# Two-block transformer on one core: the expert stages in plain fp32, experts ordered by count on chip and run in ten passes

### Which function is being tuned?

```python
def grouped_moe(h, router_w, router_b, w_gate, w_up, w_down):
    scores = jax.nn.sigmoid(t @ router_w)           # 256 x 16
    sel = scores + router_b
    group_score = lax.top_k(sel.reshape(-1, 4, 4), 2)[0].sum(-1)
    # the best group of 4 experts for each token, then its best 2 experts
    top_w = top_s / jnp.sum(top_s, axis=-1, keepdims=True)
    for e in range(16):
        he = jax.nn.silu(t @ w_gate[e]) * (t @ w_up[e])
        y = y + combine[:, e:e + 1] * (he @ w_down[e])
```

### What does the change do?

The expert products run in plain fp32, on the weights as they land: no unit is split, and `W_HIGH`, `moe_low`, `HXL`, `GXL` and POOL's part go. The freed room makes twelve weight slots out of six (three and two in `G`, five in the ring, one each in `X` and `H`).

Experts run in ten passes (`PASSES`) by their place in an order by token count, made on chip. Places 14 and 15 are experts 0 and 4, fixed, so that the first pass and its twelve loads do not depend on the routing. Places 0 to 3, the four largest, run alone with up to 128 tokens; the others two at a time with up to 64 each: one expert on PSUM partitions 0 to 63, the other on 64 to 127, each product with 64 stationary columns and its own expert's weights moving. DVE orders the counts by a comparison of all pairs (`ORDERING`), writes the order as integers (`order`), and DVE and SP read places from it into registers; from unit 12 on a load's address comes from such a register, behind a wait for `ro_order`. Lists are made per expert of a pass, gathers per group of one or two passes, and ACT and DVE each copy every second gathered bank to `HX`.

TensorE, for each pass: gate_up of both column groups, the scatter of the pass before, a gather job, the turns, the next list turn, a gather job, the down products. The core of the diff (blank lines left out, and of removed lines all):

```diff
+N_FIXED, N_SINGLE = (0, 4), 4
+HALF_CAP = CAP // 2
+PASSES = ((14, 15), (0,), (4, 5), (1,), (6, 7), (2,), (8, 9), (3,), (10, 11), (12, 13))
+N_PASSES = len(PASSES)
+GROUPS = ((0,), (1, 2), (3, 4), (5, 6), (7, 8), (9,))
+GROUP_OF = {q: (k, m) for k, passes in enumerate(GROUPS) for m, q in enumerate(passes)}
+def per_bank(k):
+    return BANK // (CAP * len(GROUPS[k]))
+GATHERS = {-1: ((0, 0), (0, 1)), 0: ((1, 0), (1, 1), (1, 2), (1, 3)), 7: ((5, 0), (5, 1)), 8: (), 9: ()}
+for _q in range(1, 7):
+    GATHERS[_q] = tuple(((_q + 3) // 2, 2 * ((_q + 1) % 2) + _j) for _j in range(2))
+GATHER_AT = {job: _n for _n, job in enumerate(job for _q in range(-1, N_PASSES) for job in GATHERS[_q])}
+N_GATHERS = len(GATHER_AT)
+MOE_SLOTS = 12
+MOE_ORDER = [(_q, _i, _w) for _q in range(N_PASSES) for _i in range(6) for _w in range(len(PASSES[_q]))]
 MOE_AT = {unit: _p for _p, unit in enumerate(MOE_ORDER)}
+assert len(MOE_ORDER) == 6 * NE and 6 * NE % MOE_SLOTS == 0
...
+        def moe_slot(p):
+            return p % MOE_SLOTS
+        def in_halves(p):
+            return moe_slot(p) in (3, 9)
 
         def moe_landed(l, p):
 
+            return (32 if in_halves(p) else 16) * (p // MOE_SLOTS + 1 + l * (6 * NE // MOE_SLOTS))
+        def moe_tiles(p):
+            s = moe_slot(p)
+            if s == 3:
+                return X[:, :, S:2 * S]
+            if s == 9:
+                return H[:, :, S:2 * S]
+            if 4 <= s < 9:
+                return by_tile(moe_ring[:, s - 4, :])
+            return by_tile(scratch((s if s < 3 else s - 7) * UW, UW))
+        MOE_RING_TAKES = (0, 1, 2, 2, 3)
+        O_IN_TAKES = (88, 90, 91, 92)
...
+        HX = [nc.alloc_sbuf_tensor_at(f"HX{i}", [P, KT, WIDE], F32, offset=at) for i, at in enumerate((CB_at, late_at))]
+        GX = scratch(5 * UW, ET, CAP)
...
+                base = 6 * NE * l
+                rows = {}
+                for p, (q, i, w) in enumerate(MOE_ORDER):
+                    place, s = PASSES[q][w], moe_slot(p)
+                    if p >= MOE_SLOTS:
+                        sp.wait_ge(unit_done, u0 + p - MOE_SLOTS + 1)
+                    elif s < 3:
+                        sp.wait_ge(unit_done, u0 - 3)
+                    elif 4 <= s < 9:
+                        sp.wait_ge(unit_done, u0 - SLOTS + MOE_RING_TAKES[s - 4] + 1)
+                    elif s > 3:
+                        sp.wait_ge(unit_done, u0)
+                    if p == MOE_SLOTS - 1:
+                        sp.wait_ge(xn_ready, KT * (8 + 2 * l))
+                    if place >= NE - len(N_FIXED):
+                        first = base + 6 * N_FIXED[place - NE + len(N_FIXED)]
+                    else:
+                        if p == MOE_SLOTS:
+                            sp.wait_ge(ro_order, 2 * l + 2)
+                        if place not in rows:
+                            rows[place] = sp.value_load(order[0:1, 1, place:place + 1], min_val=0, max_val=6 * (NE - 1))
+                        first = rows[place] + base
+                    dst = moe_tiles(p)
                     if i < 4:
                         part = slice(i % 2 * (UW // 2), (i % 2 + 1) * (UW // 2))
+                        src = moe_w[bass.ds(first + i // 2 * 2, 2), :, part]
+                        halves = [src[f].rearrange("p (k c) -> p k c", k=KT // 2) for f in range(2)]
+                        src = src.rearrange("f p n -> p f n")
+                    else:
+                        src = source(moe_w, first + i)
+                        halves = [src[:, f * UW // 2:(f + 1) * UW // 2].rearrange("p (k c) -> p k c", k=KT // 2) for f in range(2)]
+                    if in_halves(p):
+                        for f in range(2):
+                            sp.dma_start(dst[:, 4 * f:4 * f + 4, :], halves[f]).then_inc(moe_full[s], 16)
+                        continue
+                    dst = dst.rearrange("p k c -> p (k c)")
+                    if i < 4:
+                        dst = dst.rearrange("p (f n) -> p f n", f=2)
+                    sp.dma_start(dst, src).then_inc(moe_full[s], 16)
...
+                def columns(q):
+                    return (slice(0, HALF_CAP), slice(HALF_CAP, CAP)) if len(PASSES[q]) == 2 else (slice(0, CAP),)
+                def units(q, i):
+                    found = []
+                    for w in range(len(PASSES[q])):
+                        p = MOE_AT[q, i, w]
+                        pe.wait_ge(moe_full[moe_slot(p)], moe_landed(l, p))
+                        found.append(moe_tiles(p))
+                    return found
+                def gate_up(q, g):
+                    k, m = GROUP_OF[q]
+                    if g == 0:
+                        for j in range(KT // per_bank(k)):
+                            copied(GATHER_AT[k, j])
+                    elif q == 0:
+                        pe.wait_ge(ro_listed, l + 1)
                     else:
                         pe.wait_ge(mo_placed, q0 + q + 1)
+                    for half in range(2):
+                        weights = units(q, 2 * g + half)
                         for at in range(KT // 2):
+                            d = half * KT // 2 + at
+                            for c, w in zip(columns(q), weights):
+                                last = mm(PS[c, 2 + g, :].rearrange("p (f n) -> p f n", f=2),
+                                          HX[k % 2][:, d, m * CAP + c.start:m * CAP + c.stop],
+                                          w.rearrange("p (f k) n -> p f k n", f=2)[:, :, at, :],
+                                          start=(d == 0), stop=(d == KT - 1), skip_group_check=True)
+                                if at == KT // 2 - 1:
+                                    last.then_inc(unit_done, 1)
+                def turn_products(q):
...
+                def down_part(q, h, n, weights):
+                    for f in range(2):
+                        cut = slice(4 * f + 2 * n, 4 * f + 2 * n + 2)
+                        for c, w in zip(columns(q), weights):
+                            last = mm(PS[c, n, :].rearrange("p (a n) -> p a n", a=2), GX[:, 2 * h + f, c], w[:, cut, :],
+                                      start=(h + f == 0), stop=(h + f == 2), skip_group_check=True)
+                            if f and n:
+                                last.then_inc(unit_done, 1)
+                    return last
+                def down_products(q):
+                    for job in GATHERS[q]:
+                        copied(GATHER_AT[job])
+                    pe.wait_ge(mo_gtready, q0 + q + 1)
                     for h in range(2):
+                        weights = units(q, 4 + h)
                         for n in range(2):
+                            down_part(q, h, n, weights)
...
+                gather(0, 0)
+                pe.wait_ge(ht_low, 4 * (l + 1))
+                gather(0, 1)
+                for q in range(N_PASSES):
+                    gate_up(q, 0)
+                    if q == 0:
+                        turn_list(0, 5)
+                    gate_up(q, 1)
+                    if q:
                         scatter(q - 1)
+                    jobs = GATHERS[q]
+                    for job in jobs[:1]:
+                        gather(*job)
+                    turn_products(q)
+                    if q + 1 < N_PASSES:
+                        turn_list(q + 1, 3)
+                    for i, job in enumerate(jobs[1:]):
+                        if i:
+                            copied(GATHER_AT[jobs[i - 1]])
+                        gather(*job)
+                    if q < N_PASSES - 1:
+                        down_products(q)
                 spilled = pe.value_load(over[0:1, 0:1], min_val=0, max_val=1)
+                down_last(N_PASSES - 1)
...
+                place()
+                counts, key, rank, caps = (w(i)[:, 0:NE] for i in (2, 3, 4, 5))
+                square = ORDERING.rearrange("p (a b) -> p a b", b=NE)
+                across = lambda ap: ap.unsqueeze(1).to_broadcast([P, NE, NE])
+                down = lambda ap: ap.unsqueeze(2).to_broadcast([P, NE, NE])
+                step(dve.tensor_copy(counts, PS[:, 3, 2 * NE:3 * NE]))
+                step(stt(out=key, in0=counts, scalar=float(NE), in1=tab("last"), op0=ALU.mult, op1=ALU.subtract))
+                step(tt(square, across(key), down(key), ALU.is_ge))
+                step(dve.tensor_reduce(rank, square, AX.X, ALU.add))
+                step(tt(square, across(rank), down(tab("iota")[:, 0:NE]), ALU.is_equal))
+                step(tt(square, square, across(tab("ids")), ALU.mult))
+                step(dve.tensor_reduce(w(6)[:, 0:NE], square, AX.X, ALU.add))
+                dve.tensor_copy(order[0:1, 0, :], w(6)[0:1, 0:NE]).then_inc(ro_order, 1)
+                ts(order[0:1, 1, :], w(6)[0:1, 0:NE], 6.0, None, ALU.mult).then_inc(ro_order, 1)
+                step(ts(caps, rank, N_SINGLE + 0.5, float(HALF_CAP), ALU.is_lt, ALU.mult))
+                step(ts(caps, caps, HALF_CAP + 0.5, None, ALU.add))
```

(91 more changed lines are left out.)

392 lines of the change are left out of this document (89 added, 303 removed).

### Where does the old version spend its time?

One profiled execution on the slowest core, in us unless ns is written; L12 is line 12 of the kernel. 1 busy time (PEld: TensorE's weight loads), 2 busy tenths in 40 slices (PEclk: granted clock), 3 DMA queues, 4 the chain that ended last, 5 costly groups with the idle time before them and its releaser, 6 DMA issues.

```text
span 2201.1 us, 31548 instructions
## 1 busy us (share of the span) xinstructions
PE 2129.1 (97%) x13310; PEld 1893.1 (86%) x13310; DVE 1488.7 (68%) x1594; ACT 1080.6 (49%) x1197; POOL 156.9 (7%) x48
## 2 busy tenths in 40 slices
PE   9999999998999999998999999999999899899998
PEld 7888888767999999997999889878888889788887
DVE  4896776436777777746877554767777544777775
ACT  4222232325443543445343554667667555677674
POOL 0000000000000000000000000021222000121222
PEclk9999999999999999999999999899999999999999
DMA  8676857522788678744888434488889334589895
GB/s 325 208 246 238 302 201 277 213 82 96 284 286 315 225 285 316 269 164 153 296 300 298 140 120 154 161 314 334 322 318 341 132 118 154 199 336 333 320 342 210
DMA packets 171553, 535.25 MB, mean 243 GB/s; under 512 B 11776, under 2 KB 80712, under 8 KB 147472
## 3 DMA queue, kind: packets, MB, share of 16 engines
q1 hardware_dynamic: 169728, 524.33, 66.1%
q0 software_dynamic: 944, 5.72, 0.7%
q10 hardware_dynamic: 736, 3.12, 0.4%
HBM read 532.06 MB, written 1.06 MB: 242 GB/s over the span
## 4 chain that ended last, share of the span: by engine, by line
PE 80%; DVE 9%; ACT 6%; DMA 4%; issue 2%; SPq 0%; DVEq 0%; ACTq 0%
PE PS L1017 16%; PE PS L1597 12%; PE PS L939 11%; PE PS L1089 7%; PE PS L1039 7%; PE PS L1632 7%; PE PS L978 5%; PE PS L1144 4%; DMA X<-moe_w 2%; DVE x_parts L2956 2%; ACT W_HIGH L2196 2%; PE PS L1525 1%; DVE ring_low L2456 1%; PE PS L908 1%; PE PS L836 1%
## 5 line engine op out<-in xcount | busy, mean ns | idle before, releaser
L1017 PE MATMUL PS<-h_parts,FFN_HIGH 128*128 128x256 f32 x2112 | 383.1, 284 | 2.9 <-DVE h_parts L2437 2.9
L1017 PEld LDWEIGHTS PS<-h_parts,FFN_HIGH 128*128 128x128 f32 x2112 | 329.0, 192 | 3.7 <-issue 3.4
L1017 PE MATMUL PS<-h_parts,ring_low 128*128 128x256 f32 x1056 | 298.7, 283 | 0.0
L2956 DVE TENSOR_TENSOR moe_low<-moe_ring,W_HIGH 128x2048 fp32r<-128x2048 f32 x98 | 228.5, 2336 | 76.3 <-ACT W_HIGH L2196 76.2
L2464 DVE TENSOR_TENSOR ring_low<-ring,FFN_HIGH 128x2048 fp32r<-128x2048 f32 x99 | 226.7, 2290 | 36.6 <-ACT FFN_HIGH L1860 36.3
L2495 DVE SCALAR_TENSOR_TENSOR roots<-CB,cond_rows,roots 128x1024 f32<-128x1024 f32 x186 | 238.3, 1281 | 9.0
L2196 ACT ACTIVATE W_HIGH<-moe_ring 128x2048 fp32r<-128x2048 f32 x112 | 214.2, 1914 | 58.8 <-PE PS L1597 33.1
L1860 ACT ACTIVATE FFN_HIGH<-ring 128x2048 fp32r<-128x2048 f32 x99 | 189.1, 1910 | 97.4 <-DMA ring<-down_w 87.0
L1017 PEld LDWEIGHTS PS<-h_parts,ring_low 128*128 128x128 f32 x1056 | 202.6, 192 | 0.0
L1597 PE MATMUL PS<-moe_low,HXH 128*128 128x512 f32 x504 | 199.1, 395 | 0.0
L1597 PE MATMUL PS<-W_HIGH,HXH 128*128 128x512 f32 x392 | 158.7, 405 | 2.0 <-DVE moe_low L2956 2.0
(11 more groups left out here) (398 smaller groups left out, 4899.3 us busy)
## 6 DMA issues: line engine op xcount, KB each, us to landing
moe_ring<-moe_w SPq DMA_DIRECT2D x160, 1024.0 KB, 5.4
CB<-mod_rows SPq DMA_DIRECT2D x192, 512.0 KB, 5.8
ring<-up_w SPq DMA_DIRECT2D x88, 1024.0 KB, 4.9
ring<-lin_w SPq DMA_DIRECT2D x55, 1024.0 KB, 4.8
ring<-down_w SPq DMA_DIRECT2D x43, 1024.0 KB, 5.5
X<-moe_w SPq DMA_DIRECT2D x30, 1024.0 KB, 5.7
CB<-mod_dual SPq DMA_DIRECT2D x96, 128.0 KB, 2.6
ring<-mod_w SPq DMA_DIRECT2D x8, 1024.0 KB, 8.5
```

The lines of the kernel that those rows point to most:

```text
L1017: return mm(PS[:, i % 2, h * S:(h + 1) * S], a[:, k, h * P:(h + 1) * P], b[:, k, :], start=start, stop=(k == KT - 1 and j == 2), skip_grou ...
L2956: tt(moe_low_tiles(l, p), moe_tiles(l, p), w_high_tiles(p), ALU.subtract).then_inc(w_low, 1)
```

### How fast was the old version?

| | us |
|---|---|
| median of 3 runs | 2207.78 (2205.08 to 2209.91) |
| span of the profiled execution | 2201.1 |
| median less that span (launch and end around it) | 6.7 |
| busy: TensorE | 2129.1 (97%) |
| busy: DVE | 1488.7 (68%) |
| busy: ACT | 1080.6 (49%) |
| busy: POOL | 156.9 (7%) |

### What happened to the run time?

Run time went down by 4.9%.

The changed kernel took 2099.9 us (median of 4 runs, 2095.5 to 2101.7) against 2207.4 for the kernel before on the same chip: a ratio of 0.9512, 95% interval 0.9495 to 0.9528. The profiled execution spans 2096.7 us where the one before spanned 2201.1.

The account below looks back on a forecast made before the run. TensorE was taken to bound the two expert stages; each falling to 263 us saves 54.4 and 53.4, 107.8 off the runs' median of 2207.8, giving 2100 us. Range 2076 to 2148, the forecast's own 2088 to 2114.

Parts of the forecast that it names:

- the stage forecast: Each changed expert stage, first gather product to last down product: 263 us, from 317.4 and 316.4.
- products and their edges: Expert stage's plain fp32 products, ten passes at 0.853 us, 204.7; edges between whole-width and half-width products, 3.9 us.
- scatters: Expert stage: nine of ten scatters before the last down product, 1.92 us each, 17.3 us.
- gathers: Expert stage: four groups of two passes, 15.4 us, and two groups of one pass, 5.8 us.
- turns, list turns, spares: Expert stage: ten times four turns 4.4 us, ten list turns 1.8 us, spare products 1.6 us.
- waits for copies: TensorE's waits for ACT and DVE copies, about 0.95 us in most passes: 9.3 us a stage, bounds 3 to 20.
- residue taken over: Half of the 7 us that the account of the old stage missed, added to the changed stage.
- the one price without a row: One-pass groups' gather products of 128 columns: taken at 0.09 us each, between 0.06 and 0.12.
- The rival of partial overlap: Paired products on column halves overlap only in part, factor 1.27: 33 us a stage, 2166 us; chance 0.08.
- the rival of no overlap: Halves with 512 moving columns don't overlap: 123 us more a stage, 2346 us in all; chance 0.05.
- the margin: Weight stream, 245 of 263 us a stage, stays hidden down to 2.98 us a unit, 352 GB/s.
- rival, 2074: Waits and edges in the expert stages are hidden: 13 us a stage less, 2074 us; chance 0.08.

Follow-up runs that it names:

- run 2: Not a label in the kept text, which only has "4 runs, 2095.5 to 2101.7": the changed kernel's timed runs, median 2099.9 us against 2207.4 before.
- the padded run: The kernel before with unused tables and an order tile added, so later tiles lie at the changed kernel's addresses: 2203.0 us against 2203.8, ratio 0.9991.
- the run without halves: The changed kernel with every product of a paired pass on all 128 columns and output partitions: 2339.0 us, ratio 1.0601 to the kernel before.
- the run with later waits: The changed kernel with each wait for a gathered bank's copy moved to the product that needs it: 2082.3 us, ratio 0.9446 to the kernel before.
- the repeat: The changed kernel once more, unedited, timed beside the kernel before: 2095.6 us, ratio 0.9512.
- the two block runs: The changed kernel's paired passes with the experts' products in blocks, not turns: blocks of four 2126.9 us; all eight gate or up products per expert 2207.6 us.

### Why the prediction came out as it did

**The sum's slip.** Its terms, 204.7 + 17.3 + 21.2 + 4.4 + 1.8 + 1.6, add to 251.0; the text says 246.5. Carried on, the stage is 267.7 and not 263, the saving 98.4 and not 107.8, the forecast 2109. This step failed, and by it the stage forecast, 4.5 us too low. The terms against the chain, in us a stage:

| term | predicted | measured |
|---|---|---|
| products and their edges | 204.7 + 3.9 | 210.0 |
| scatters | 17.3 | 18.2 |
| gathers | 21.2 | 22.9 |
| turns, list turns, spares | 7.8 | 7.9 |
| waits for copies | 9.3 | 8.3 |
| residue taken over | 3.5 | |
| sum | 267.7 (263 in the text) | 267.3 |

The residue was taken over without a cause. 3.4 of the 7 us behind it were lost in the old first stage's two half-clock stretches (at 1409.4 and 1440.1, 1.7 each), which the new stages do not have; that the residue fits is luck. In its place products and edges took 1.4 us more than their terms, scatters 0.9 and gathers 1.7. Among the gathers the one price without a row was low: 32 products of 128 columns took 3.52 us, 0.11 each, not 0.09, and so near the upper bound of 0.12.

**What filled the gap.** From 2109.4 to the 2099.9 measured there are 9.5 us: 0.7 more from the stages (99.1, counted on the chain's events), 5.3 less span outside them (7.4 less ahead, 2.1 more between), 0.4 from the kernel before's median in these runs, and 3.1 by which the runs' medians fell more than the two profiled spans (107.5 against 104.4). The prediction took the untouched work as unchanged. 5.6 of the 7.4 us arose by 420 us, as in the padded run: 1.7 from one half-clock stretch less, the rest from the shifted tiles. None of the 9.5 us was forecast, so the 2100 was hit by luck.

**The halves.** Right in mechanism and price: 0.43 us for a pair's records, where the earlier trace rows had only shorter products. The rival of partial overlap (a factor of 1.27) falls by 13.88 against 13.93. So does the rival of no overlap; the run without halves shows what it would have cost, 2339 us where that rival had 2346. The Trainium skill, TensorE: Matmul & The Clock Gate, "Measured speedup vs the span model", has 2.38 times for three column tiles; two tiles here reach 2.0 (27.47 against 13.88), so the loss that the prediction weighed does not show.

**The stream.** Right that it is hidden, too careful on the margin. The rate in the stage was read from 10 us windows beside the old stage's work, 380 and 343 GB/s; in the changed stage, windows of 20 us at full share (columns as before):

```profile
1420.00:1440.00 20.00, 20.00 (x73) 10.00 (x69) 3.36 (x9) 1.85 (x4) 0.00 (x0) 1.00 1.04 400
...
1520.00:1540.00 20.00, 19.17 (x69) 8.61 (x68) 3.79 (x11) 2.44 (x6) 0.00 (x0) 1.00 1.04 403
...
1580.00:1600.00 20.00, 20.00 (x81) 11.02 (x77) 2.94 (x8) 2.32 (x5) 0.00 (x0) 1.00 1.04 403
```

A unit is 1.049 MB, so 2.6 us, not 2.76. Landing took longer, not shorter, as more loads stand in line at once; the earlier trace rows had 5.3 us:

```profile
moe_ring<-moe_w SPq DMA_DIRECT2D x80, 1024.0 KB, 11.4
```

That costs nothing with twelve slots; with eight, TensorE waits 6.5 to 6.8 us a stage for loads.

**Waits and ordering.** Right: about 0.83 us a pass for DVE's gather copy (0.95 predicted), none for a load, the ordering on DVE hidden (16 steps in 4.1 us, where 17 in 4.5 were predicted). That the waits could be hidden by their place alone (rival, 2074) was possible: the run with later waits took 2082. A single pass took 26.3 us and a paired one 26.5, as stated (24 to 27).

**The clock.** No gain was counted. In the changed kernel's profile neither stage has a half-clock stretch (one in the repeat), where the stages before had two and one of 3.4 us: some 5 of the 99 us, at 1.7 each; the repeat's first stage, with one, is 1.7 us longer than its second.

### What carries over to other kernels?

Two products on the two column halves of TensorE, each with its own weights, cost one if they are issued in turns; in long blocks the gain goes, and at sixteen records a block it took all that this change had won. A wait belongs at the first instruction that needs it: idle time put down to "issue" behind a copy was such a wait, and moving it gave 0.6% more. Compare the work that you don't touch as well: shifted tiles moved it here. And check a sum's terms against the trace even where its total is hit: here a slip and gains left out had the same size.

### What was not expected of the hardware?

- TensorE starts products out of program order when they go to different column halves: with eight or sixteen records of one half ahead, the other half's first record started beside the fifth or the thirteenth (1405.53, 1478.22 in the timelines above), that is four records early each time. The Trainium skill, TensorE: Matmul & The Clock Gate, "The mechanism", says that products start and end strictly in program order; the starts in the traces of the two block runs do not agree, and the measurement decides (of ends, which the profile models, they show nothing). Within one half the tiles follow in program order, as far as their names tell. Whether the four are records or two fp32 products of two records each, no run tells.
- The same products on rounded fp32 run 2% faster (125.3 us against 128.0 for the group above) with their tiles shifted by unused tables. Which tile's address does it was not tried, and whether the whole kernel keeps the gain stays open.
